# One set of activations moved a stage earlier in a Winograd feed-forward, and its stores with it

**Profiler page.** The page is one execution under the profiler, slowest core; times in us unless marked ns, Lnnn a source line. Parts: engine busy times, 40 slices in busy tenths (PEclk is TensorE's granted clock), DMA queues, the critical chain, the costliest instruction groups (busy, mean ns, idle before and its releaser), DMA issues. The chain is left out here.

```text
span 2037.0 us, 26144 instructions
## 1 busy us (share of the span) xinstructions
PE 1932.2 (95%) x9378; PEld 1612.0 (79%) x9378; DVE 1171.1 (57%) x1537; ACT 962.3 (47%) x1633; POOL 361.9 (18%) x204
## 2 busy tenths in 40 slices
PE   5899989898999999998999999999999999999998
PEld 4778878687878878786887888887888888888886
DVE  5735555555566656552431112277777777788874
ACT  4435454554556555543533423223765765532341
POOL 0211121121111211111211344441000000021002
PEclk9999999899999999999999999999999999999999
DMA  6663444736252535436346544555675776663422
GB/s 188 145 184 76 135 93 86 131 60 163 51 170 57 161 59 135 93 113 119 73 62 153 181 142 140 173 184 199 243 267 205 269 260 214 218 226 136 165 83 83
DMA packets 210128, 300.17 MB, mean 147 GB/s; under 512 B 37096, under 2 KB 127848, under 8 KB 203136
## 3 DMA queue, kind: packets, MB, share of 16 engines
q1 hardware_dynamic: 197824, 290.37, 50.3%
q10 hardware_dynamic: 12224, 8.72, 1.3%
HBM read 207.75 MB, written 91.29 MB: 147 GB/s over the span
## 5 line engine op out<-in xcount | busy, mean ns | idle before, releaser
L708 PE MATMUL gp<-r1h,w_hi 128*128 128x512 f32 x1152 | 462.5, 401 | 28.4 <-ACT ev L1049 23.9
L709 PE MATMUL gp<-r1l,w_hi 128*128 128x512 f32 x1152 | 455.3, 395 | 0.0
L710 PE MATMUL gp<-r1h,w_lo 128*128 128x512 f32 x1152 | 455.0, 395 | 0.0
L1951 POOL TENSOR_TENSOR w_lo<-w_raw,w_hi 128x1024 fp32r<-128x1024 f32 x88 | 216.1, 2456 | 935.3 <-ACT w_hi L1044 935.3
L708 PEld LDWEIGHTS gp<-r1h,w_hi 128*128 128x128 f32 x1152 | 220.9, 192 | 76.8 <-ACT ev L1049 18.1
L710 PEld LDWEIGHTS gp<-r1h,w_lo 128*128 128x128 f32 x1152 | 219.9, 191 | 47.6
L709 PEld LDWEIGHTS gp<-r1l,w_hi 128*128 128x128 f32 x1152 | 220.7, 192 | 42.6
L964 PE MATMUL scores<-xh,qh 128*128 128x512 f32 x512 | 200.3, 391 | 1.9 <-ACT res L1352 1.7
L968 PE MATMUL scores<-xh,ql 128*128 128x512 f32 x512 | 199.2, 389 | 0.0
L966 PE MATMUL scores<-xl,qh 128*128 128x512 f32 x512 | 199.2, 389 | 0.0
L1044 ACT ACTIVATE w_hi<-w_raw 128x1024 fp32r<-128x1024 f32 x88 | 93.1, 1057 | 153.1 <-DMA w_raw<-in_w_in 112.6
(11 more groups left out here) (328 smaller groups left out, 3636.9 us busy)
## 6 DMA issues: line engine op xcount, KB each, us to landing
xraw<-xo_d SPq DMA_DIRECT2D x54, 1024.0 KB, 5.1
proj_d<-ev SPq DMA_DIRECT2D x128, 256.0 KB, 2.6
rq<-in_w_ff SPq DMA_DIRECT2D x32, 1024.0 KB, 8.4
w_raw<-in_w_in SPq DMA_DIRECT2D x56, 512.0 KB, 9.4
xo_d<-res SPq DMA_DIRECT2D x78, 256.0 KB, 3.3
xo_d<-ring SPq DMA_DIRECT2D x60, 256.0 KB, 3.0
xtok<-in_x SPq DMA_DIRECT2D x16, 512.0 KB, 4.2
pr<-proj_d SPq DMA_DIRECT2D x16, 512.0 KB, 4.3
```

Source lines behind the costliest of these rows:

```text
L708: pe.matmul(gp[half][:], wh[slot][:, k, :], mh[:, k, t], start=(k == 0), stop=False)
L709: pe.matmul(gp[half][:], wh[slot][:, k, :], ml[:, k, t], start=False, stop=False)
L710: mm = pe.matmul(gp[half][:], wl[slot][:, k, :], mh[:, k, t], start=False, stop=(k == KT - 1))
L1951: pool.tensor_tensor(wl[slot][:], raw[slot][:], wh[slot][:].bitcast(F32), ALU.subtract).then_inc(w_split, 1)
```

**Timings so far.**

- runs: 2031.64, 2034.66, 2038.96 us, median 2034.66
- the profiled execution: 2038.96 us, its span 2037.0 us
- TensorE busy: 1932.2 us, 95% of the span
- VectorE busy: 1171.1 us, 57%
- ScalarE busy: 962.3 us, 47%
- GpSimd busy: 361.9 us, 18%
- mean granted clock of TensorE: 0.985
- DRAM traffic: 300.17 MB, 147 GB/s

**Reference program.**

```python
hn = rms_norm(h, norm_ffn_w[l])
u = jax.nn.relu(jnp.einsum('bsd,df->bsf', hn, w_ff1[l]))
h = h + jnp.einsum('bsf,fd->bsd', u * u, w_ff2[l])
```

**Modification.** In ScalarE's list the pairs of the B11 quarter move from the end of `hidden` at idx 2 into `hidden` at idx 1, behind the two copies there; each waits for its unit's addition of stage 1 as before. In SyncE's list the four stores of the quarter move from idx 2 to idx 1. Nothing else changes.

```diff
@@ hidden_stores
                 for u in range(UN):
-                    if idx == 2:
+                    if idx == 1:
                         sp.wait_ge(u_done, done + u + 1)
                         sp.dma_start(xo_d[made, O_B11, :, u, :], res[:, u, 0:HALF]).then_inc(st_b11, 16)
@@ hidden
                 for u in range(UN):
+                    if idx == 1 and g < GROUPS:
+                        act.wait_ge(ev_b, 3 * UN * g + u + 1)
+                        relu_square(3 * UN * g + u, res[:, u, lo])
                     if idx == 2:
                         if u == 0:
                             act.wait_ge(st_t1, 16 * UN * (g + 1))
                             act.wait_ge(t_done, 16 * (g + 1))
                         copied(s, u, res[:, u, hi])
-                for u in range(UN if idx == 2 and g < GROUPS else 0):
-                    act.wait_ge(ev_b, 3 * UN * g + u + 1)
-                    relu_square(3 * UN * g + u, res[:, u, lo])
-                for u in range(UN):
                     if idx == 3:
```

**Estimate beforehand.** TensorE was taken to set the pace (busy 874.28 of the last 887.00 us). Stalls of 24.0 us plus 9.0 us of clock loss, 33.0 us, added to 2034.66 gave 2067.7 us, range 2056 to 2075.

**Outcome.** The edit cost 1.7% of the run time.

| | before | changed |
|---|---|---|
| median of 4 runs | 2033.15 us (2031.57 to 2038.96) | 2067.53 us (2065.81 to 2070.80) |
| the profiled execution | 2038.96 us, span 2037.0 | 2072.99 us, span 2071.0 |
| TensorE busy | 1932.2 us | 1943.2 us |
| mean granted clock | 0.985 | 0.977 |

The ratio is 1.0166, its 95% interval 1.0141 to 1.0191: the change costs 1.7%.

The account below looks back on a forecast made before the run.

Parts of the forecast that it names:

- The chain: Groups 0 to 3, first addition through pairs, high parts and copy to TensorE's stage 3: 9.72 us, stalls summing to 24.0 us.
- Who is waited for: Start of stage 3, groups 0 to 3: TensorE's new waits would be on ScalarE's copies, 5.4 to 6.3 us.
- The clock: TensorE's granted clock falls behind each of four stalls, 2.25 us lost each time, 9.0 us in all.
- The stores and loads at nothing: SyncE's earlier stores and delayed xraw and rq loads cost nothing; without cover, each microsecond would cost four.
- What comes back later: After the stalls nothing is won back; what could come back was bounded by 5.2 us.
- Rival (c): No change, 2034.66 us: moved pairs free if ScalarE got the first addition 5.4 to 6.3 us earlier; chance 0.04.
- The waits of the earlier trace rows: TensorE at line 964 waits 5.2 us, 6 times, on ScalarE's copy at L1352; made by VectorE's queue, and stay.
- rival (d): Faster, 2029.5 us: ScalarE, freed at stage 3, delivers later parts sooner and the 5.2 us of L1352 waits vanish; chance 0.02.

Follow-up runs that it names:

- experiment 4: Changed kernel with ScalarE's four copies of stage 2 ahead of the high parts of stage 4, groups 0 to 3: 2051.02 us, ratio 1.0068.
- experiment 5: Kernel before with only the pairs of units 0 and 1 moved to idx 1, other pairs and all stores left: 2056.86 us, ratio 1.0109.
- experiment 6: Changed kernel with VectorE's additions of stage 1 ahead of the low parts for stage 3, groups 0 to 3: 2057.83 us, ratio 1.0128.
- experiment 1: Changed kernel with its four stores back at idx 2, so only the pairs move: 2067.29 us, ratio 1.0158.
- Experiment 3: Changed kernel with 24 unused matmuls of 512 columns on TensorE ahead of stage 3, groups 0 to 3: 2060.58 us, ratio 1.0117.
- experiment 2: Kernel before with only the four stores moved to idx 1, pairs left where they were: 2062.82 us, ratio 1.0126.
- experiment 8: Changed kernel with the edits of experiment 4, experiment 6 and Experiment 7 together: 2035.98 us, ratio 0.9999.
- experiment 9: Kernel of Experiment 7 with SyncE's stores of turned quarters ahead of the load of rq: 2035.55 us, ratio 0.9983.
- Experiment 7: Kernel before with two copies of stage 0 ahead of the high parts for stage 3 on ScalarE, groups 0 to 4: 2037.30 us, ratio 1.0008.

**Why the prediction came out, and where it did not.**

**The total.** 2067.7 us was forecast and 2067.53 measured. That the two meet within 0.2 us is partly luck: the change was forecast at 33.0 us and is 34.4 by the medians (34.0 by the lengths), and the kernel before came out 1.5 us lower in this comparison (2033.15) than the 2034.66 that the forecast was added to.

**The chain.** Right in place and in size: 9.72 us after the first addition was forecast and 9.79 are there; stalls of 5.37, 6.24, 6.26 and 6.13 us, and 5.40, 6.30, 6.33 and 6.31 were measured, only in groups 0 to 3. Experiments 4, 5 and 6 take one link out each and find what the sum says without it: 2.62 by the sum and 2.71 found, 3.92 and 3.96, 3.84 and 3.81 (the expectation of experiment 5 had 3.9, that of experiment 6 had 3.7). The Relu and Square took the 0.59 us each of the earlier trace rows, 4.75 us for eight, so the 5.8 us that the prediction estimated from the Trainium skill (ScalarE: Activation LUTs, Rules for kernel authors) would have been 1 us too long in each group. The Trainium skill states that budget for an activation with its bias as a [128,1] pointer operand, and `relu_square` passes none.

**Who is waited for.** The prediction said that the profile would name ScalarE's copies. It names VectorE's `ql`, which ends 0.11 us ahead of the matmul. That `ql` belongs to stage 4, and the kernel makes stage 3 wait for no such thing; experiment 4 puts it later and the stall gets shorter. The copy is the one that TensorE waits for, and the name in brackets misleads.

**The clock.** 2.25 us for each stall was taken as the middle of 1.7 and 2.8; it was 2.9, 2.2, 2.2 and 2.3, together 9.6 for 9.0. So close a size is partly luck: in experiment 1 the same four stalls lost 7.3. Experiment 3 shows that it is the clock and not contention: with TensorE fed through the wait, the granted clock stays 1.00 and 9.3 us come back at the four stalls. The Trainium skill (TensorE: Matmul & The Clock Gate, Why this matters for your kernels) tells one to leave no idle gaps between bursts of matmuls, and these runs agree, with the clock falling after 6.1 us of idle time and in two of three cases after 2.55.

**The stores and loads at nothing.** The forecast was right for the changed kernel, with next to no margin. In group 1 the load went out at 1522.19, which is the forecast 1513.8 plus the 8.36 us by which that group runs late, and after 6.3 us it was there at 1528.5, ahead of `xh` at 1528.95. In groups 0 and 3 it took 6.8 us, and `xh` began within 0.1 us of the landing. That was cover from the early pairs, not a property of the move: with the pairs left in place (experiment 2) the same four stores cost 25 us. The prediction named this cover and its price ("each microsecond would cost four") but only within the change as a whole.

**What comes back later.** Nothing did, as forecast: the stalls and slow matmuls make 33.9 of the 34.0 us.

**Rival (c), no change.** Its condition was wrong. It said that the pairs would be free if the first addition came early enough. Experiment 6 lets ScalarE have it with no wait, and 3.8 us a group remain, since the pairs still stand in front of copies that had 0.91 us of lead. Both have to be put right, the additions and the copies (experiment 8).

**The waits of the earlier trace rows.** Two things were wrong here. The 5.2 us, 6 times, are not what the matmuls waited: that view adds the waits of the weight loads (PEld) at the same line to those of the matmuls (PE), and the matmuls' own are 1.7 us, twice. Start to start, the places where a copy was late cost 3.2 us in all, which is what experiment 9 wins back; so the bound in rival (d) and on what could come back was 3.2 and not 5.2. And the prediction said that VectorE's queue makes these waits. That is one link of two: `qh` does wait 10.10 us for VectorE's weight sum, but the copies were late only because they stood behind it. Experiment 7 takes that away by an order on ScalarE, whereupon a store takes its place, and experiment 9 takes the store away by an order on SyncE. Neither error had a part in the sum, since these waits stayed in the changed kernel (1.8 us, 3 times, by the name of the copy).

Why a wait of about 2.55 us brought the clock down in two groups and not in a third stays open.

**What to carry to other kernels.**

Before an instruction is moved up in an in-order list, write down two things: whether what it waits for is there by then, and how much lead the next instruction behind it has that feeds the bounding engine. Here the lead was 0.91 us and 4.75 us of work, plus 2.4 us of waiting, went in front of it. The same holds for the engine that only issues DMAs: a store that waits holds up the loads behind it, and moving work earlier is worth something only where somebody had been waiting for it.

**What was not expected of the hardware.**

- The granted clock fell after waits of TensorE of only 2.55 and 2.56 us (experiment 4, groups 1 and 2), where the two waits of the kernel before at the same line (1.2 and 0.5 us), one of 1.67 us (experiment 4), one of 2.38 us (experiment 8) and a third of 2.56 us (experiment 4, group 3) left it at full.
- The loss behind a stall did not go by its length: 1.6 to 2.9 us behind stalls of 5.4 and 6.3 us (7 to 14 matmuls of 512 columns at the lower level; the changed kernel and experiment 1), 1.6 to 3.0 us behind stalls of 2.9 to 4.4 us (experiments 2, 5 and 6), 1.5 and 1.7 us behind two of 2.7 us. The price is one for each stall, and not one for each microsecond of it.
- The granted clock also fell with TensorE never idle, behind 24 matmuls of 4 columns near 2000 us of the kernel before (0.66 in the window from 2000 to 2005), and in experiment 3 it stayed at 1.00 behind the same 24.
- Matmuls that compute nothing of use made the kernel 6.9 us faster by the medians (9.3 at the four stalls), as they kept the clock up through four waits.
